# A decoder step on eight cores: the past's softmax in two parts, the first weighed among the key heads

## The chip, the cores and the metric

The kernel runs on the 8 cores of one Trainium2 chip. Every core runs the same program on its share of the tokens, and the cores do not talk to each other. The time is that of the slowest core, in device microseconds: 850.74 us before the change, the median of 3 runs (843.52 to 851.43).

## The reference

One layer of a decoder, for a prompt of 512 tokens and for 8 sample sequences with one new token and 4096 past tokens each. All in fp32, width 2048:

```
z = rmsnorm(h, g_mix) @ w_in            # q, k, v (8 heads x 128) and u, v_g (8 groups x 128)
w = softmax(s1) - lam * softmax(s2)     # two maps of 64 columns per head, ALiBi bias
o = w @ v                               # the sample: over 4096 past keys and its own
h = h + concat(rmsnorm(o), u * chunk_gate(v_g)) @ w_out
h = h + square(relu(rmsnorm(h) @ w_up)) @ w_down
h = h + (p @ w_ple_proj) * sigmoid(rmsnorm(h) @ w_ple_gate);  y = rmsnorm(h)
```

The past of a sample sequence lies in 32 pages of 128 rows of keys and 32 of values, 512 KB a page, found through a page table. A core holds one sample sequence and 64 prompt tokens. What the change touches is the sample's attention over its past.

## The kernel before

The program is written by hand, engine by engine; what stands in an engine's code is its order, and semaphores tie the engines. No planner is at work. The stages, as TensorE (PE) goes through them:

1. Queries and up-gates (`unit`, L710 to L722): 16 products of 2048 x 128 weights.
2. **Key heads** (`keys`, L728 to L745), eight of them. The weights and inputs are split into a high and a low part; VectorE and ScalarE make the parts of a head's weights (`split_key_lo` L1417, `split_key_hi` L1061), two halves a head, into three places in turn. After a head PE computes the scores of the head before it (`scores`, L768) and turns the weights of the one before that (`turn_weights`, L779).
3. Eight gate groups (`unit` again), from slabs of 1 MB.
4. **Sums**: 16 products of the prompt's attention weights with the inputs (`sum_inputs`, L799). Between them stands `weigh` (L822): the probabilities of two pages of the past times their values, four products into one PSUM bank `ps_n`.
5. **Values**: eight products (`unit`, L722), then the wide stage: w_out, w_up, w_down and the gate, 320 pieces of 512 KB of weights, each split by ScalarE (L1184) and VectorE (L1658) and multiplied three times by PE (L991).

**The past's pages.** GpSimd (POOL) fetches 64 pages (`fetch`, L624 to L633) by indirect DMA into a ring of six places: 32 of keys, then 32 of values. A fetch waits until the page that held its place is used: `k_used` for keys, `v_used` for values. VectorE scores a key page in two operations (`score`, L1489 and L1491), one page at one place of a head and two or three at another; it scores 11 pages in heads 0 to 3, four in head 4, three in head 5, four in head 6, three in head 7, seven beside the gate groups. After the last page follow the softmax's steps once: bias and maximum over the rows of a partition (`softmax_max`, L1496 and L1502), PE's transposition of the maxima (`turn_max`), the maximum over partitions (`softmax_max_all`, L1509, L1511), PE's spreading of it (`spread_max`), the subtraction (`softmax_shift`, L1516, L1518), ScalarE's exponents (L1142), the sums (`sum_keys`, L1524).

**SP's queue** fetches all weight slabs, each when its place in SBUF is free. Places of the page ring become weight places when the last value page in them is used (`PAGE_PLACE_ENDS`): then the wide stage's second to fourth slab (OUT0 + 1 to OUT0 + 3 in the code) may be fetched. The three places for split weight halves (`w_hi`, `w_lo`, 12 KB a partition each) stand idle between the last key head and the end of the sums.

## Time and profile before

| | us |
|---|---|
| median of 3 runs | 850.74 |
| the runs | 851.43, 843.52, 850.74 |
| the profiled execution | 846.2 |
| its slowest core, core 1, first to last instruction | 844.3 |
| its fastest core, core 4 | 829.6 |

| engine of core 1 | busy us | share |
|---|---|---|
| PE | 788.7 | 93% |
| DVE (VectorE) | 598.2 | 71% |
| ACT (ScalarE) | 434.7 | 51% |
| POOL (GpSimd) | 120.7 | 14% |

The core moved 257.68 MB at a mean of 305 GB/s. Its chain of waits goes through PE for 44% of the span and through DMA for 32%. The time is the slowest core's, so all times of the trace that follow are core 1's where no other is named. Busy PE counts overlapping products once, and a product's end is modelled, so 93% busy does not say that PE sets the time. Names such as `page` or `w_lo` are the program's tiles, and L822 is line 822 of the kernel.

### The profile page before, as it was taken

Reading aid. Unit: us, or ns where it says so; the run is one execution under the profiler, and the core shown is the slowest. Engines: PE = TensorE matmul, PEld = TensorE weight load, DVE = VectorE, ACT = ScalarE, POOL = GpSimd, SP = SyncE. Lnnn points to the kernel's source line nnn. Section 1 sums busy time; section 2 is a strip of 40 time slices with the busy share of each in tenths; the row PEclk is TensorE's granted clock in tenths of the full one; section 3 lists DMA queues with packets and bytes.
Section 4 is the critical chain, followed back from the end, with each engine's and each line's share of the span. In section 5 each row is a group of like instructions: output and inputs, shape, how many; then the busy total and the mean of one; then the engine's idle time right before and its main releaser. Section 6 shows DMA issues by size and latency. Waiting matters only on the chain.

```text
span 844.3 us, 10657 instructions; the slowest of 8 cores (829.6 to 844.3 us)
## 1 busy us (share of the span) xinstructions
PE 788.7 (93%) x4241; PEld 519.1 (61%) x4241; DVE 598.2 (71%) x684; ACT 434.7 (51%) x520; POOL 120.7 (14%) x114
## 2 busy tenths in 40 slices
PE   4889999999979999899999999999999999999985
PEld 4889999999723369555555555555545555454443
DVE  3533688999511224789888888888878787787886
ACT  2321312112201003578777777777767667676766
POOL 2413432333133400000110111111000000000000
PEclk9989999999999999999999999999999999999998
DMA  8987995569998979999998999999999999999991
GB/s 235 300 271 261 310 291 201 210 213 294 342 334 245 299 275 318 332 330 343 345 330 277 346 337 345 338 338 342 344 342 336 345 343 339 330 347 343 342 335 60
DMA packets 42934, 257.68 MB, mean 305 GB/s; under 512 B 5006, under 2 KB 7182, under 8 KB 16642
## 3 DMA queue, kind: packets, MB, share of 16 engines
q1 hardware_dynamic: 33252, 222.47, 78.5%
q0 software_dynamic: 9632, 34.52, 13.0%
q8 instruction: 34, 0.56, 0.3%
q14 instruction: 16, 0.13, 0.1%
HBM read 255.90 MB, written 1.07 MB: 304 GB/s over the span
## 4 chain that ended last, share of the span: by engine, by line
PE 44%; DMA 32%; DVE 11%; ACT 7%; issue 6%; POOL 0%; SPq 0%; ACTq 0%
PE acc L991 16%; PE acc L722 12%; DMA weight_slot<-wide 8%; DVE w_lo L1658 7%; DMA weight_slot_pages<-wide 6%; PE acc L740 6%; PE acc L799 5%; ACT w_hi L1184 5%; DMA weight_slot_dead<-wide 4%; DMA weight_slot_sums<-wide 4%; DMA page<-cache_v,rows 3%; DMA weight_slot<-w_in 3%; DMA weight_slot_keys<-wide 2%; PE ps_n L822 1%; DMA x_chunk<-x_chunk 1%
## 5 line engine op out<-in xcount | busy, mean ns | idle before, releaser
L1658 DVE TENSOR_TENSOR w_lo<-weight_slot,w_hi 128x1024 fp32r<-128x1024 f32 x128 | 157.5, 1248 | 32.3 <-ACT w_hi L1184 31.2
L991 PE MATMUL acc<-w_hi,in_hi 128*65 128x512 f32 x384 | 153.9, 401 | 12.9 <-DVE w_lo L1658 11.6
L1184 ACT ACTIVATE w_hi<-weight_slot 128x1024 fp32r<-128x1024 f32 x128 | 134.1, 1058 | 51.3 <-DMA weight_slot<-wide 28.2
L991 PE MATMUL acc<-w_hi,in_lo 128*65 128x512 f32 x384 | 151.2, 394 | 0.0
L991 PE MATMUL acc<-w_lo,in_hi 128*65 128x512 f32 x384 | 150.8, 393 | 0.0
L991 PE MATMUL acc<-w_hi,hid_hi 128*65 128x512 f32 x256 | 104.0, 406 | 6.3 <-DVE w_lo L1658 6.0
L722 PE MATMUL acc<-x_chunk,weight_slot 128*128 128x129 f32 x704 | 87.5, 287 | 17.5 <-DMA weight_slot<-w_in 15.9
L991 PE MATMUL acc<-w_lo,hid_hi 128*65 128x512 f32 x256 | 100.7, 394 | 0.0
L991 PE MATMUL acc<-w_hi,hid_lo 128*65 128x512 f32 x256 | 100.7, 393 | 0.0
L722 PEld LDWEIGHTS acc<-x_chunk,weight_slot 128*128 128x128 f32 x704 | 85.8, 203 | 19.6 <-DVE x_chunk L1341 11.0
L991 PEld LDWEIGHTS acc<-w_hi,in_hi 128*65 128x65 f32 x384 | 51.9, 135 | 70.0 <-DVE w_lo L1658 33.2
L1658 DVE TENSOR_TENSOR w_lo<-weight_slot_pages,w_hi 128x1024 fp32r<-128x1024 f32 x60 | 73.3, 1237 | 15.4 <-ACT w_hi L1184 14.7
L1184 ACT ACTIVATE w_hi<-weight_slot_pages 128x1024 fp32r<-128x1024 f32 x60 | 63.0, 1059 | 22.8 <-PE acc L991 13.6
L991 PEld LDWEIGHTS acc<-w_hi,in_lo 128*65 128x65 f32 x384 | 51.9, 135 | 36.8
L991 PEld LDWEIGHTS acc<-w_lo,in_hi 128*65 128x65 f32 x384 | 52.1, 136 | 25.5
L991 PEld LDWEIGHTS acc<-w_hi,hid_hi 128*65 128x65 f32 x256 | 34.5, 135 | 46.7 <-DVE w_lo L1658 22.2
L685 POOL TENSOR_TENSOR relu_sq<-relu 65x512 f32<-65x512 f32 x16 | 23.9, 1495 | 270.7 <-ACT relu L1271 270.7
L1658 DVE TENSOR_TENSOR w_lo<-weight_slot_dead,w_hi 128x1024 fp32r<-128x1024 f32 x44 | 54.3, 1250 | 10.5 <-ACT w_hi L1184 10.2
L1658 DVE TENSOR_TENSOR w_lo<-weight_slot_sums,w_hi 128x1024 fp32r<-128x1024 f32 x42 | 51.9, 1246 | 11.3 <-ACT w_hi L1184 11.0
L1658 DVE TENSOR_TENSOR w_lo<-weight_slot_keys,w_hi 128x1024 fp32r<-128x1024 f32 x42 | 51.2, 1234 | 11.5 <-ACT w_hi L1184 11.0
L1579 DVE TENSOR_SCALAR xv<-acc,gains 128x512 f32<-128x512 f32 x16 | 12.0, 752 | 66.4 <-PE acc L799 61.7
L1184 ACT ACTIVATE w_hi<-weight_slot_dead 128x1024 fp32r<-128x1024 f32 x44 | 46.3, 1061 | 15.5 <-DMA weight_slot_dead<-wide 9.3
(262 smaller groups left out, 1121.6 us busy)
## 6 DMA issues: line engine op xcount, KB each, us to landing
weight_slot<-wide SPq DMA_DIRECT2D x64, 1024.0 KB
weight_slot<-w_in SPq DMA_DIRECT2D x33, 1024.0 KB
weight_slot_pages<-wide SPq DMA_DIRECT2D x30, 1024.0 KB, 16.7
weight_slot_dead<-wide SPq DMA_DIRECT2D x22, 1024.0 KB, 17.5
weight_slot_keys<-wide SPq DMA_DIRECT2D x21, 1024.0 KB, 17.5
weight_slot_sums<-wide SPq DMA_DIRECT2D x21, 1024.0 KB
x_raw<-x_rest SPq DMA_DIRECT2D x4, 770.0 KB, 11.0
weight_slot_keys<-w_in SPq DMA_DIRECT2D x3, 1024.0 KB, 10.1
```

The source lines that it names most:

```text
L685: pool.tensor_tensor(relu_sq[:, j % 2, :], relu[:, j % 2, :], relu[:, j % 2, :], ALU.mult).then_inc(relu_squared, 1)
L722: ins = pe.matmul(acc[:, bank, 0:cols], w[:, k, :], moving(k), start=(k == 0), stop=(k == KT - 1))
L740: ins = pe.matmul(acc[:, bank, 0:b - a], w[:, m % W_RING, at], x[:, k, a:b], start=(k == 0 and w is w_hi and x is x_hi), stop=(k == KT - 1 ...
L799: ins = pe.matmul(acc[:, bank, :], x[:, c, ft % SLAB_K * P:(ft % SLAB_K + 1) * P], wt[:, c, :, :].rearrange("p h n -> p (h n)"), start=(c ...
L822: ins = pe.matmul(ps_n[TILE * j:TILE * (j + 1), :], probs[:, g:g + 2, :].rearrange("p g c -> p (g c)"), page[:, (NPG + page_j) % RING, i * ...
L991: ins = pe.matmul(acc[0:TO, bank, :], x[:, t, :], w[:, (V_PIECES + m) % W_RING, k * BANK:(k + 1) * BANK], start=(m == FIRST_PIECE[e] and k ...
L1184: act.activation(w_hi[:, m_all % W_RING, :], slot[slot_of(s)][:, at:at + PIECE], ACT.Copy).then_inc(whi_done, 1)
L1579: dve.tensor_scalar(xv[:, ft * XV + TO:ft * XV + TO + SEQ], bank, gains[:, G_MIX + ft:G_MIX + ft + 1], None, ALU.mult).then_inc(acc_left, 1)
L1658: dve.tensor_tensor(w_lo[:, m_all % W_RING, :], slot[slot_of(s)][:, at:at + PIECE], w_hi[:, m_all % W_RING, :].bitcast(F32), ALU.subtract) ...
```

## The change

The 32 pages are cut into a first part of 12 and a second of 20, with a running maximum. The first part has its own bias, maximum, transposition, spreading, shift, exponents and sum: these stand in key heads 4 to 6 on VectorE, PE and ScalarE. Its values are weighed into `ps_n` in key heads 5 to 7, one pair of pages in the middle of a head and one at its end. The second part goes where all of it went, into another bank, `ps_o`, from the fifth of the sums on. At the end each part is scaled by the exponent of its own maximum less the common one, and they are added.

Twelve value pages are fetched between the key pages, in the same six places. The second part's values have six places more, `page_more`, which lie over `w_hi` and `w_lo`; so they wait for the last key head, and the first pieces of the wide stage wait for the last `weigh`. OUT0 is issued by SP after the third slab of values, not after the first; the following order is that of before otherwise. VectorE scores three pages in head 4 rather than four, and one more beside the gate groups.

```diff
+RING, MORE = 6, 6
+FIRST_PART = 12
+def page_fetches():
+    order = [(PAGE_K, g) for g in range(16)]
+    for k, v in ((16, 0), (17, 2), (18, None), (19, 4), (20, None), (21, 6), (22, 8), (23, None), (24, 10)):
+        order.append((PAGE_K, k))
+        if v is not None:
+            order += [(PAGE_V, v), (PAGE_V, v + 1)]
+    order += [(PAGE_K, g) for g in range(25, NPG)]
+    order += [(PAGE_V, g) for g in range(FIRST_PART, NPG)]
+    fetches, turn_of_six = [], 0
+    for kind, g in order:
+        if kind == PAGE_V and g >= FIRST_PART and (g - FIRST_PART) % (RING + MORE) < MORE:
+            place = RING + (g - FIRST_PART) % (RING + MORE)
+        else:
+            place = turn_of_six % RING
+            turn_of_six += 1
+        fetches.append((kind, g, place))
+    return fetches
...
-WEIGH_FROM = 2
+WEIGH_FROM = 4
...
+        page_more = top.again().tensor("page_more", [P, MORE, H * QK])
...
-            for s in range(K0, V0 + 1):
+            for s in range(K0, V0 + 3):
                 slab(s)
             slab(OUT0)
-            for s in range(V0 + 1, V0 + 4):
-                slab(s)
+            slab(V0 + 3)
...
+            def fetch(kind, g):
+                before = page_before(kind, g)
+                if before is not None:
+                    pool.wait_ge(k_used if before[0] == PAGE_K else v_used, before[1] + 1)
+                elif page_place(kind, g) >= RING:
+                    pool.wait_ge(group_done, E_GV)
...
                     if k == HALF_K - 1:
                         ins.then_inc(key_half_done, 1)
+                        between()
...
             for h in range(H):
-                keys(h)
+                keys(h, {4: lambda: turn_max(0), 5: weigh_first, 6: weigh_first, 7: weigh_first}.get(h, nothing))
+                if h == 4:
+                    spread_max(0)
                 if h >= 1:
                     scores(h - 1)
                 if h >= 2:
                     turn_weights(h - 2)
+                if h >= 5:
+                    weigh_first()
...
-                        ins = pe.matmul(ps_n[:, 2 * j:2 * j + 2], o_rows[:, c * QK:(c + 1) * QK],
-                                        pick[:, i, 2 * c:2 * c + 2], start=True, stop=True)
+                        for part, bank in enumerate((ps_n, ps_o)):
+                            ins = pe.matmul(bank[:, 2 * j:2 * j + 2], o_rows[:, part, c * QK:(c + 1) * QK],
+                                            pick[:, i, 2 * c:2 * c + 2], start=True, stop=True)
...
+            def exponents_of_pages(part):
+                pages = (slice(0, FIRST_PART), slice(FIRST_PART, NPG))[part]
+                act.wait_ge(shifted, part + 1)
+                act.activation(probs[:, pages, :], probs[:, pages, :], ACT.Exp).then_inc(probs_ready, 1)
...
                     split_key_hi(2 * h + 2)
+                if h == 5:
+                    exponents_of_pages(0)
                 if h >= 2:
                     exponents(h - 2)
...
                 if h >= 1:
                     score_pages(1)
+                if h == 4:
+                    assert scored == FIRST_PART
+                    softmax_max(0)
+                if h == 5:
+                    softmax_shift(0)
...
-                score_pages((3 if h % 2 == 0 else 2) if h >= 1 else 1)
+                score_pages((3 if h in (2, 6) else 2) if h >= 1 else 1)
+                if h == 4:
+                    softmax_max_all(0)
+                if h == 6:
+                    sum_keys(0)
                 keys(h)
```

**VectorE in key head 4.** Before, from the head's first scored page (page 11) on (`s_raw` are the raw scores, `wt` the turned weights, `w_lo` the low parts of the next head's weights):

```order
L1489 TENSOR_TENSOR page<-page,q_all 128x1024
L1491 TENSOR_REDUCE s_raw<-page 128x16
L1479 TENSOR_TENSOR wt<-ps_t,rstd_key 128x4x64
L1417 TENSOR_TENSOR w_lo<-weight_slot_49,w_hi 128x1024
L1469 RECIPROCAL row_r<-row_l 128x1
L1473 TENSOR_SCALAR mix_w<-lam_sel,row_r 128x128
```

VectorE at the same place of the change, to the head's end (`mx_part` are the maxima that PE transposes, `mx_diag` what it spreads):

```order
L1566 TENSOR_TENSOR page<-page,q_all 128x1024
L1568 TENSOR_REDUCE s_raw<-page 128x16
L1578 SCALAR_TENSOR_TENSOR probs<-s_raw,key_bias 128x192
L1586 TENSOR_REDUCE mx_part<-probs 128x16
L1556 TENSOR_TENSOR wt<-ps_t,rstd_key 128x4x64
L1494 TENSOR_TENSOR w_lo<-weight_slot_49,w_hi 128x1024
L1546 RECIPROCAL row_r<-row_l 128x1
L1550 TENSOR_SCALAR mix_w<-lam_sel,row_r 128x128
...
L1595 TENSOR_REDUCE mx_col<-ps_o 16x1
L1597 TENSOR_SCALAR mx_diag<-ident,mx_col 16x16
```

The first part's bias and maxima stand right behind page 11; two more pages are scored where the line of dots is (three before).

**GpSimd's fetches.** Before, behind the small tables, 26 key pages and then the value pages:

```order
L670 DMA w_first<-w_first 128x8
L671 DMA b_first<-b_first 128x8
L633 DMA page<-cache_k,rows 128x1024 x26
L633 DMA page<-cache_v,rows 128x1024 x32
L685 TENSOR_TENSOR relu_sq<-relu 65x512 x16
```

The same place of the change:

```order
L684 DMA page<-cache_k,rows 128x1024 x11
L684 DMA page<-cache_v,rows 128x1024 x2
L684 DMA page<-cache_k,rows 128x1024
L684 DMA page<-cache_v,rows 128x1024 x2
L684 DMA page<-cache_k,rows 128x1024 x2
L684 DMA page<-cache_v,rows 128x1024 x2
...
L684 DMA page<-cache_k,rows 128x1024 x7
L684 DMA page_more<-cache_v,rows 128x1024 x6
L684 DMA page<-cache_v,rows 128x1024 x6
L684 DMA page_more<-cache_v,rows 128x1024 x6
L684 DMA page<-cache_v,rows 128x1024 x2
```

Six pairs of value pages now stand between the key pages. As places and order have it, value page 3 comes into the place of key page 15, value page 5 into that of key page 17, value page 7 into that of key page 19.

**TensorE in key heads 4 to 6** of the change, without the heads' own products (L787, which stand before and behind each row of `ps_o<-ident` and after each head's last `page` row); before, only the L816 and L827 kinds stood there:

```order
L751 MATMUL ps_o<-ident,mx_part 16x128
...
L840 MATMUL ps_o<-mx_diag,ones 128x16
L816 MATMUL ps_s<-k_t,qd 128x512
L827 MATMUL ps_t<-mix_w,pr 128x128 x4
...
L872 MATMUL ps_n<-page,probs 32x512 x4
...
L816 MATMUL ps_s<-k_t,qd 128x512
L827 MATMUL ps_t<-mix_w,pr 128x128 x4
L872 MATMUL ps_n<-page,probs 32x512 x4
```

The maxima's transposition waits in the middle of head 4, a pair of pages is weighed in the middle of head 5, and another at its end.

## Rows read from the trace of the kernel before

**Rows 1.** The cores of the profiled execution: span, mean granted TensorE clock.

```profile
...
core 1: 844.3 us, clock 0.989
...
core 4: 829.6 us, clock 0.995
...
```

**Rows 2.** Core 1 by stage: stretch, busy us, granted clock, DMA share, GB/s.

```profile
...
126.00:168.00 42.00, 41.60 (x334) 39.84 (x333) 37.60 (x51) 8.92 (x15) 12.75 (x11) 1.00 0.59 205
...
168.00:210.00 42.00, 41.71 (x344) 40.10 (x343) 39.48 (x60) 8.60 (x20) 15.20 (x13) 1.00 0.79 255
...
223.00:247.00 24.00, 21.98 (x77) 8.98 (x75) 7.42 (x13) 4.96 (x6) 5.62 (x6) 1.00 1.00 342
...
247.00:260.00 13.00, 9.35 (x30) 3.30 (x30) 2.10 (x3) 0.00 (x0) 3.13 (x4) 0.87 0.86 281
...
260.00:309.00 49.00, 48.66 (x195) 18.47 (x193) 9.16 (x20) 4.01 (x8) 15.59 (x17) 1.00 0.87 275
...
341.00:800.00 459.00, 441.72 (x1907) 243.44 (x1907) 382.08 (x360) 334.00 (x362) 23.92 (x16) 1.00 0.99 337
...
```

**Rows 3.** Waits of SP's DMA queue: total us, times, longest us.

```profile
...
SPq L537 <- DVE w_lo L1658: 416.2, 148, 9.2
...
```

**Rows 4.** Waits of TensorE from 130 to 340 us: total, times, longest.

```profile
...
PE ps_n L822 <- DMA page<-cache_v,rows: 6.0, 3, 3.6
...
```

**Rows 5.** TensorE over the sums and values: start, us, instructions, [idle before].

```profile
...
242.04 1.06 PE L822 MATMUL ps_n<-page,probs 128*32 128x512 f32 x8 [2.02 <-DMA page<-cache_v,rows]
...
250.77 1.06 PE L822 MATMUL ps_n<-page,probs 128*32 128x512 f32 x8 [3.65 <-DMA page<-cache_v,rows]
...
251.77 5.40 PE L799 MATMUL acc<-wt,weight_slot_sums 128*128 128x512 f32 x8
...
258.09 3.70 PE L799 MATMUL acc<-wt,weight_slot_sums 128*128 128x512 f32 x8
...
309.06 3.84 PE L722 MATMUL acc<-xv,weight_slot 128*128 128x130 f32 x32
...
316.31 1.84 PE L947 MATMUL ps_n<-pick,o_rows 128*128 128x2 f32 x16
...
340.83 0.45 PE L991 MATMUL acc<-w_hi,in_hi 128*65 128x512 f32 x1 [0.45 <-DVE o_all L1643]
...
```

**Rows 6.** The same view of core 4: the first wide product.

```profile
...
326.86 0.45 PE L991 MATMUL acc<-w_hi,in_hi 128*65 128x512 f32 x1 [0.45 <-DVE o_all L1643]
...
```

**Rows 7.** TensorE among the key heads, core 1.

```profile
...
137.82 0.48 PE L740 MATMUL acc<-x_hi,w_hi 128*128 128x258 f32 x2
...
149.44 1.02 PE L768 MATMUL ps_s<-k_t,qd 128*128 128x512 f32 x2
...
162.72 1.02 PE L768 MATMUL ps_s<-k_t,qd 128*128 128x512 f32 x2
...
164.14 1.13 PE L779 MATMUL ps_t<-mix_w,pr 128*128 128x128 f32 x8 [0.40 <-DVE mix_w L1473]
...
```

**Rows 8.** VectorE in key head 4 of core 1.

```profile
...
142.23 1.23 DVE L1417 TENSOR_TENSOR w_lo<-weight_slot,w_hi 128x1024 fp32r<-128x1024 f32 x1 [1.27 <-ACT w_hi L1061]
...
144.17 1.22 DVE L1489 TENSOR_TENSOR page<-page,q_all 128x1024 f32<-128x1024 f32 x1
...
146.55 0.41 DVE L1479 TENSOR_TENSOR wt<-ps_t,rstd_key 128x256 f32<-128x256 f32 x1
...
155.97 0.41 DVE L1448 TENSOR_TENSOR k_t<-acc,rstd 128x256 f32<-128x256 f32 x1
...
```

**Rows 9.** VectorE, bias and maxima of all 32 pages.

```profile
...
220.27 0.68 DVE L1496 SCALAR_TENSOR_TENSOR probs<-s_raw,key_bias 128x512 f32<-128x512 f32 x1
...
220.99 1.02 DVE L1502 TENSOR_REDUCE mx_part<-probs 128x16 f32<-128x512 f32 x1
...
```

**Rows 10.** GpSimd's timeline: one page fetch among the key heads.

```profile
...
155.99 0.93 POOL L633 DMA_INDIRECT page<-cache_k,rows  x1 [0.72 <-DVE s_raw L1491]
...
```

**Rows 11.** Core 1 by single us, columns as in Rows 2.

```profile
...
161.00:162.00 1.00, 1.00 (x10) 1.00 (x10) 1.00 (x2) 0.49 (x1) 0.00 (x0) 1.00 0.05 20
...
```

More of the change, by code:

```diff
@@ L125, with page_place, page_landed, page_before @@
 PAGE_SLOT_ENDS = [max(s for s in range(SLABS) if SLOT_OF[s] == SLOT_PAGES + i) for i in range(2)]
-RING = 6
-PAGE_PLACE_ENDS = [max(g for g in range(NPG) if (NPG + g) % RING // 2 == i) for i in range(3)]
+RING, MORE = 6, 6
+PAGE_K, PAGE_V = "k", "v"
+FIRST_PART = 12
[16 more added lines that the diff above has]
+    return fetches
+FETCHES = page_fetches()
+FETCH_OF = {(kind, g): i for i, (kind, g, place) in enumerate(FETCHES)}
+def page_place(kind, g):
+    return FETCHES[FETCH_OF[kind, g]][2]
+def page_landed(kind, g):
+    i = FETCH_OF[kind, g]
+    return 16 * sum(place == FETCHES[i][2] for _, _, place in FETCHES[:i + 1])
+def page_before(kind, g):
+    i = FETCH_OF[kind, g]
+    return next((FETCHES[n][:2] for n in range(i - 1, -1, -1) if FETCHES[n][2] == FETCHES[i][2]), None)
+PAGE_PLACE_ENDS = [max(g for kind, g, place in FETCHES if kind == PAGE_V and place // 2 == i) for i in range(3)]
 E_Q, E_U = 0, H
@@ L365, in build_layer @@
         rstd_key = top.tensor("rstd_key", [P, SEQ // P])
+        small = top.again()
         sumsq = top.tensor("sumsq", [P, T])
+        mx_all, ls_part, d_old, l_sum, o_part = (small.tensor(name, [P, 2, 2 * H]) for name in (
+            "mx_all", "ls_part", "d_old", "l_sum", "o_part"))
+        mx_col, mx_diag = small.tensor("mx_col", [2 * H, 1]), small.tensor("mx_diag", [2 * H, 2 * H])
+        assert small.at <= top.at
         eps = top.tensor("eps", [P, 1])
@@ L443, in build_layer @@
         own_kept = sem("own_kept")
-        page_in = [sem(f"page_in{s}") for s in range(RING)]
+        page_in = [sem(f"page_in{s}") for s in range(RING + MORE)]
         k_times_q, k_used, v_used = sem("k_times_q"), sem("k_used"), sem("v_used")
@@ L492, in build_layer, with page_at @@
         HALF_K = KT // 2
+        def page_at(kind, g):
+            place = page_place(kind, g)
+            return page[:, place, :] if place < RING else page_more[:, place - RING, :]
         def half(i):
@@ L663, in _ @@
             pool.wait_ge(group_done, E_K - 1)
-            for g in range(RING):
-                fetch(t_in["cache_k"], g, g)
+            for kind, g, _ in FETCHES[:RING]:
+                fetch(kind, g)
             for to, name in ((dist, "dist"), (tri, "tri")):
@@ L726, in chunk_cols, with keys @@
                 return x_chunk[:, k, :]
-            def keys(h):
+            def keys(h, between):
                 banks = take_banks(E_K + h)
@@ L1171, in _ @@
             act.wait_ge(w_turned, H)
-            act.activation(o_rows[:, :], ps_n[:, :], ACT.Copy).then_inc(o_copied, 1)
+            for part, bank in enumerate((ps_n, ps_o)):
+                ins = act.activation(o_rows[:, part, :], bank[:, :], ACT.Copy)
+            ins.then_inc(o_copied, 1)
             def split_hi(m):
@@ L1520, in softmax_shift, with sum_keys @@
                                   ).then_inc(shifted, 1)
[L1522 to L1524 removed]
+            def sum_keys(part):
+                pages, _ = pages_of(part)
+                dve.wait_ge(probs_ready, part + 1)
+                dve.tensor_reduce(ls_part[:, part, :], probs[:, pages, :].rearrange("p g c -> p c g"), AX.X, ALU.add
                                   ).then_inc(sum_part, 1)
@@ L1587, in _ @@
             sums_out(1)
[L1588 removed]
+            sum_keys(1)
             dve.wait_ge(gv_summed, 1)
@@ L1600, in after @@
                 dve.wait_ge(merge, steps)
-            for ft in range(WEIGH_FROM, KT):
+            for ft in range(2, KT):
                 sums_out(ft)
@@ L1675, in norm_scale @@
                                          ).then_inc(attn_ready, 1)
+            dve.wait_ge(merge_exp, 2)
+            mstep(dve.tensor_tensor(l_sum[:, :, :], l_sum[:, :, :], d_old[:, :, :], ALU.mult))
+            after()
+            mstep(dve.tensor_tensor(l_sum[:, 0, :], l_sum[:, 0, :], l_sum[:, 1, :], ALU.add))
+            after()
+            mstep(dve.tensor_tensor(l_sum[:, 0, :], l_sum[:, 0, :], d_self[:, :], ALU.add))
+            after()
+            mstep(dve.reciprocal(l_sum[:, 0, :], l_sum[:, 0, :]))
+            after()
             for h in range(H):
@@ L1691, in _ @@
             dve.wait_ge(merge_exp, 2)
-            mstep(dve.tensor_tensor(o_part[:, :], ps_n[:, 0:2 * H], d_old[:, :], ALU.mult))
-            mstep(dve.tensor_tensor(l_sum[:, :], l_sum[:, :], d_old[:, :], ALU.mult))
-            after()
-            mstep(dve.tensor_tensor(l_sum[:, :], l_sum[:, :], d_self[:, :], ALU.add))
+            for part, bank in enumerate((ps_n, ps_o)):
+                mstep(dve.tensor_tensor(o_part[:, part, :], bank[:, 0:2 * H], d_old[:, part, :], ALU.mult))
             mstep(dve.tensor_tensor(d_self[:, :].rearrange("p (h m) -> p h m", m=2),
```

173 lines of the change are left out of this document (90 added, 83 removed).

## The prediction, made blind

> **What bounds the kernel now.** I read the cores first. Core 1 needs 844.3 us, core 4 829.6 [rows 1]; the first product of the wide stage starts at 340.83 on core 1 and at 326.86 on core 4 [rows 5, 6]. 14.0 us late there, 14.7 late at the end: what is lost before the wide stage comes out at the end in full.
>
> The stages say why [rows 2]. From 341 to 800 us the DMA share is 0.99 at 337 GB/s, and SP's queue waits 416 us for VectorE to free a place [rows 3]: a slab is asked for the moment it can be, and the transfers never run dry. PE is busy 442 of 459 us there, so it could give some us, not many. That stage has a fixed amount to move, and starts when the stage ahead of it has released its places. Earlier the transfers have room: share 0.59 from 126 to 168 us and 0.87 from 260 to 309, while PE is busy 41.6 of 42 and 48.7 of 49 us. So **up to the values PE's time decides**, and its only waits of weight are for value pages, 6.0 us in three, 3.6 the longest [rows 4]. The long one costs twice: PE stands until 250.77, and the next eight products take 5.40 us where later ones take 3.70 [rows 5]; the granted clock of 247 to 260 us is 0.87 of full [rows 2], part of it at the lower level of 1.2 GHz, after that standstill. 5.40 - 3.70 = 1.7 us.
>
> **The change, part by part, on core 1.** A head's products of keys take 11.6 us (137.82 to 149.44), the scores and turned weights behind them 1.7, a head 13.3 [rows 7].
>
> *Maxima in head 4.* PE reaches the middle of head 4 at 137.8 + 5.8 = 143.6 and now waits for the maxima of twelve pages. VectorE works on a head later than PE: it finishes page 11, the twelfth, at 146.55, and head 4's keys leave it between 155.6 and 156.4, over 6 us after PE made them [rows 8]. Bias and maxima of all 512 elements took 0.68 + 1.02 us [rows 9]; 192 are between 3/8 of that, 0.6, and all, 1.7. I take 0.8, near the proportional end, since these two grow with elements. PE goes on at 147.4: **3.8 us of standstill** (3.6 to 4.7), as long as the one that cost the clock, so 1.7 more (0 to 1.7). The transposition adds 0.3. At the head's end PE waits for `softmax_max_all`: VectorE has one page less (1.22 + 1.22 less overlap, 2.4 us) and 0.8 + 0.5 more, so it comes at about 154.9; PE, slowed, at 155.2, and needs no wait; at full clock it would wait 1.4. Spreading: 0.2. Head 5 starts at 157.1 and not 151.1: +6.0.
>
> *Weighing in heads 5 to 7.* Six pairs at 1.06 us [rows 5] move from the sums: +6.3 here, -6.3 there. The question is the fetches. A value page is asked for when the key page in its place has been scored. Fetch 155.99 (issue 0.93 us) is the last of its batch, and the transfers fall silent at 161 (share 0.05) [rows 10, 11]: landed 5 us after its start. POOL starts 0.3 us behind VectorE.
> The small steps are those of head 4: between 146.55 and the keys' scaling at 155.6 lie three pages, 7.2, wt 0.35, w_lo 1.2 and the join 0.4 [rows 8].
> - End of head 5: PE is there at 157.1 + 11.6 + 1.05 + 1.7 = 171.4. Value page 3 follows key page 15. VectorE ends head 4 at 155.7, makes w_lo (1.3 wait for w_hi, 1.2), bias and row maximum 0.8, page 14 2.4, the shift of the first part 0.6, wt 0.35: 162.3. Then w_lo's second half: ScalarE, in order, does the pages' exponents, the head's exponents and w_hi, 164.2; w_lo 165.4, join 0.4, page 15: 168.2. Fetch 168.5, landed 173.5: **2.1 us of wait**. Head 6 starts at 174.7 against 165.0.
> - Middle of head 6, PE at 180.5. Value page 5 follows key page 17: page 16 to 170.6, the keys' scaling 0.8, then 3.3 as above and 2.4, 177.1; landed 182.4: **1.9**.
> - End of head 6, PE at 191.0. VectorE's second w_lo waits for w_hi, whose place PE frees in the middle of that head: 180.5 + 1.1 + 1.2 + 0.4, then pages 18 and 19, 4.8: 188.0. Value page 7 lands at 193.3: **2.3**. Head 7 starts at 194.4 against 178.3.
> - Head 7's pairs come in time: their places were freed by PE and by pages 20 and 22.
>
> Sum of the heads: waits 3.8 + 2.1 + 1.9 + 2.3 = 10.1, clock 1.7, pairs 6.3, small products 0.5, less the 0.4 us that PE waited at 164.14 [rows 7]: **+18.2 us**. The three shorter waits are nearest to the one of 2.02 at 242.04 [rows 5], and the granted clock from 223 to 247 us is 1.00 [rows 2]; 0 to 1.7 each, I take 0.
>
> *Sums.* Away go the waits, 6.0, their clock, 1.7, six pairs, 6.3: **-14.0**. New waits I cost at nothing: ten pairs over twelve sums of 3.7 us, twelve places, the first six fetched beside the gate groups. Cover lost: the transfers there are full as it is (share 1.00 at 342 GB/s from 223 to 247 [rows 2]), so a page late by 2 us would cost 2.
>
> *Values and merge.* PE turns both banks: sixteen records for eight products took 1.84 us [rows 5], doubled: **+1.7**. A second copy of a bank on ScalarE and four small VectorE steps lie beside PE's eight products of the values. OUT0 + 1 and OUT0 + 2 are asked for after the twelfth sum, not the fourteenth and fifteenth, since their places' last pages are 21 and 23, not 27 and 29; the transfers had 13% free then, and what the earlier issue moves ahead is at most what was in flight at 309: two thirds of a slab, **-2 us** (0 to -2).
>
> The values start 18.2 - 14.0 = 4.2 us late, the wide stage 5.9; less up to 2: **+5 us**. Against the profiled execution's 846.2 that is 851. The median of the runs, 850.74, lies 4.5 above that execution and the lowest run 2.7 below, so I say **852**.
>
> **The rivals.**
> 1. *The pages land sooner.* Speaks for it: transfers stand at 0.59, and 512 KB at 337 GB/s are 1.6 us; with the 0.93 of the issue 2.5 us is the floor. With 3 us the waits of 2.1, 1.9 and 2.3 shrink to 0.1, 0 and 0.3, 6 us less: -1, 845 to 847. Against: rows 11 show 5, with two pages and a slab ahead. The Trainium skill, "DMA: Bandwidth & Descriptors", section "Anatomy of one DMA — SWDGE (gpsimd) path", has 2.0 us plus the bytes over 436 GB/s; by that a page would take 3.2 us, an estimate near this rival. The trace does not agree with it in that stretch.
> 2. *Every standstill costs the clock.* Then the three short ones add up to 5 us, and each slowed stretch frees VectorE's places later, a loop: +9 to +12, 857. Against: the wait of 2.02, at full clock. The Trainium skill, "TensorE: Matmul & The Clock Gate", section "HAM oscillation", says that waits for data between short bursts throttle the array again and again; by it this rival would be the likelier one. The trace agrees for the wait of 3.65.
> 3. *The other side, faster: VectorE is early enough.* If page 11 is scored by 143.6 and not 146.55, the maxima cost PE nothing and the chain behind starts 5.5 us earlier; waits vanish too as in rival 1. Left: -14.0 + 6.3 + 0.5 + 1.7 - 2 = -7.5, with the 0.4 about -8, 839. It decides at 3 us of VectorE's lag. Against: that lag is over 6 us and grows in heads of four pages, none of which the change takes away before page 11.
> 4. *The wide stage gives the delay back* from PE's 17 us of idle time: 0 to +1. Against: cores 1 and 4.
>
> **Chances.** Forecast (+2 to +8) 0.42; rival 1 0.18; rival 2 and worse 0.22; rival 3 0.12; rival 4 0.06. One per cent, 8.5 us, is about what a measurement of this kernel can tell from no change. Faster by over 1%: about half of rival 3 and, for what I may have missed, some more, 0.13. Slower by over 1%: nearly all of rival 2 and the forecast's upper edge, 0.31. The range: rival 3's 839 left out for its greater part, rival 2 taken in with the runs' spread above: 842 to 863. The forecast's own range is 848 to 856.
>
> **What would show it.** In the changed profile: a wait of PE on `mx_part` of about 3.8 us in head 4, at its middle; three waits on the DMA of values of about 2 us in heads 5 and 6; the gate groups starting 18 us later than before; no wait on pages in the sums; the values starting 4 to 5 us late; the share from 126 to 210 us up from 0.59 and 0.79. I am wrong if the gate groups start under 10 us late (rivals 1, 3), if the clock falls after the short waits (rival 2), if pages of the second part come late beside a full queue in the sums, or if the end is not late by what the wide stage's start is.

## The result, and the profile after

The changed kernel takes 866.81 us (median of 4 runs), the kernel before 851.09 beside it: a ratio of **1.0204**, 95% interval 1.0130 to 1.0279. In some executions, whatever the kernel, cores show a lower granted clock and take some per cent longer; every ratio, difference and stage figure in this document leaves them or those cores out, so a ratio need not be that of the two medians. I had forecast 852 us, with 863 as the upper end. The profiled execution took 867.79.

The cores first, as in [rows 1]:

```profile
...
core 1: 866.0 us, clock 0.977
...
core 4: 850.4 us, clock 0.986
...
```

Core 1 is 21.7 us later than it was. Its first wide product, at 340.83 before [rows 5], comes at 365.32; 24.5 later, so the wide stage gave 2.8 back. I cut the time ahead of it at the first product of each stage and compare durations:

| core 1, us | before | after | difference | forecast |
|---|---|---|---|---|
| eight key heads | 104.3 | 128.6 | +24.3 | +18.2 |
| gate groups | 31.9 | 41.1 | +9.2 | 0 |
| sums | 85.5 | 71.0 | -14.5 | -14.0 |
| values | 31.8 | 36.8 | +5.0 | +1.7 |

These add up to +24.0 against a forecast of +5.9. Core 1 has one of the two longest gate stages; over the eight cores the medians move by +23.0 (heads), +1.6 (gates), -13.6 (sums) and +3.4 (values).

The waits of TensorE over these stages (total, times, longest) answer to [rows 4]:

```profile
PE ps_n L872 <- DMA page<-cache_v,rows: 9.1, 3, 4.8
PE acc L769 <- issue: 4.4, 9, 1.1
PE ps_o L751 <- DVE mx_part L1586: 3.8, 1, 3.8
```

The page waits are now in the heads (L872 is `weigh`, `ps_n` the first part). The maxima's wait, 3.75 us, is there, as forecast. "issue" means that the engine waited for nothing that the profile shows; no such line was forecast.

**Heads.** TensorE's rows for the transposition, the spread and the first four of the six pairs:

```profile
148.24 0.38 PE L751 MATMUL ps_o<-ident,mx_part 128*16 128x128 f32 x1 [3.75 <-DVE mx_part L1586]
...
156.60 0.39 PE L840 MATMUL ps_o<-mx_diag,ones 16*128 16x16 f32 x2
...
164.64 1.06 PE L872 MATMUL ps_n<-page,probs 128*32 128x512 f32 x8
...
175.74 1.06 PE L872 MATMUL ps_n<-page,probs 128*32 128x512 f32 x8 [2.32 <-DMA page<-cache_v,rows]
...
184.67 1.07 PE L872 MATMUL ps_n<-page,probs 128*32 128x512 f32 x8 [1.90 <-DMA page<-cache_v,rows]
...
198.28 1.94 PE L872 MATMUL ps_n<-page,probs 128*32 128x512 f32 x8 [4.84 <-DMA page<-cache_v,rows]
...
```

Waits of 2.32 and 1.90 were forecast at 2.1 and 1.9. The fourth is twice its forecast. GpSimd's rows show why, with the stretches of 6 us beside them (columns as in [rows 2]):

```profile
191.13 1.67 POOL L684 DMA_INDIRECT page<-cache_v,rows  x1 [0.71 <-DVE s_raw L1568]
193.07 0.94 POOL L684 DMA_INDIRECT page<-cache_k,rows  x1 [0.27 <-issue]
```
```profile
144.00:150.00 6.00, 2.25 (x14) 2.04 (x13) 5.83 (x13) 1.76 (x3) 0.93 (x1) 0.73 0.20 75
150.00:156.00 6.00, 6.00 (x38) 6.00 (x38) 5.18 (x7) 0.00 (x0) 2.58 (x2) 0.70 0.79 272
172.00:178.00 6.00, 3.68 (x28) 2.44 (x27) 4.66 (x9) 2.02 (x4) 3.16 (x3) 1.00 0.85 223
184.00:190.00 6.00, 5.33 (x44) 4.52 (x45) 5.43 (x7) 0.43 (x1) 1.25 (x1) 1.00 0.83 288
192.00:198.00 6.00, 1.45 (x10) 1.01 (x8) 5.87 (x12) 1.08 (x3) 4.48 (x5) 1.00 0.79 203
198.00:204.00 6.00, 5.72 (x35) 4.08 (x36) 2.64 (x3) 0.00 (x0) 3.63 (x4) 0.72 1.00 313
```

Page 7's fetch starts at 191.13, 2.8 us later than I had it, and lands at 198.28: 7.1 us, not 5. TensorE itself reaches that pair at 193.44, 2.4 us later than I had it, so the later start explains 0.4 us of the longer wait and the slower landing 2.1. After the waits of 3.75 and 4.84 the granted clock is 0.70 and 0.72; after those of 2.32 and 1.90 it stays at 1.00. From 148.24 to 156.60 full clock would take 6.1 us, so 2.3 are lost; from 198.28 to 206.65, where the next pair stands, 8.4 - 6.9 = 1.5.

Core 1 is not the whole story. On core 2 of the same execution no wait for a page is longer than 2.21 us, and the clock falls behind two of the three:

```profile
183.31 1.93 PE L872 MATMUL ps_n<-page,probs 128*32 128x512 f32 x8 [2.21 <-DMA page<-cache_v,rows]
195.35 1.06 PE L872 MATMUL ps_n<-page,probs 128*32 128x512 f32 x8 [1.83 <-DMA page<-cache_v,rows]
```
```profile
183.00:186.00 3.00, 2.69 (x12) 1.06 (x13) 2.93 (x5) 0.00 (x0) 0.00 (x0) 0.51 0.92 229
196.00:200.00 4.00, 4.00 (x22) 3.65 (x19) 2.99 (x5) 0.00 (x0) 3.02 (x3) 0.59 0.89 249
```

Over the heads of all eight cores, each of the 16 standstills of 3.0 us or more brought the lower clock, and 3 of the 10 of 1.5 to 2.6 us did.

**Gate groups.** The fifth group comes apart:

```profile
233.76 2.15 PE L769 MATMUL acc<-x_chunk,weight_slot_sums 128*128 128x129 f32 x16
236.18 0.27 PE L769 MATMUL acc<-x_chunk,weight_slot_sums 128*128 128x129 f32 x1 [0.26 <-issue]
...
241.36 0.27 PE L769 MATMUL acc<-x_chunk,weight_slot_sums 128*128 128x129 f32 x1 [0.46 <-issue]
...
244.27 13.24 PE L769 MATMUL acc<-x_chunk,weight_slot 128*128 128x129 f32 x96 [1.08 <-issue]
```
```profile
240.00:246.00 6.00, 3.27 (x14) 2.67 (x15) 3.84 (x5) 0.46 (x2) 2.59 (x3) 0.70 0.99 349
246.00:252.00 6.00, 6.00 (x42) 6.00 (x42) 3.05 (x5) 0.46 (x2) 2.01 (x2) 0.73 0.99 334
```

Products now start one or a few at a time, every 0.73 us or twice that, where sixteen took 2.15 just before. Then ninety-six take 13.24 us, which take 10.88 on an even core: the clock is 0.70 and 0.73 from 240 to 252. Meanwhile GpSimd issues thirteen fetches in a row from 224.64 to 242.07. Only cores 1, 2 and 3 show this (41.1, 36.5, 41.4 us of gates); the others take 32.2 to 33.9. On three of these TensorE waits 1.0 to 1.9 us for the second part's maxima.

**Values.** The turning at the merge, now 32 records instead of [rows 5]'s 16, and the unit behind it:

```profile
337.65 0.36 PE L1014 MATMUL ps_o<-pick,o_rows 128*128 128x2 f32 x2
337.87 0.50 PE L1014 MATMUL ps_n<-pick,o_rows 128*128 128x2 f32 x2
...
340.36 5.96 PE L769 MATMUL acc<-xv,weight_slot_sums 128*128 128x130 f32 x32
```
```profile
336.00:342.00 6.00, 6.00 (x38) 6.00 (x38) 0.42 (x3) 4.44 (x5) 0.00 (x0) 0.66 0.97 333
342.00:348.00 6.00, 6.00 (x44) 6.00 (x43) 1.64 (x4) 0.37 (x1) 0.00 (x0) 0.77 0.86 326
```

There is no wait here, and PE shows as busy throughout. Yet the clock falls in the middle of the small products, and the unit behind takes 5.96 us instead of 3.74. It falls so on five of the eight cores; on the other three the stage takes 33.6 us.

### The profile page after: what moved, and what is told of

The parts are those of the page before. It is cut to its first block, busy times and chain, and to the rows that moved or that the text cites. A ratio compares the mean times of both kernels' runs of the same rounds, so it can differ in the third digit from the quotient of the medians.

```text
span 866.0 us, 10710 instructions; the slowest of 8 cores (849.4 to 866.0 us)
## 1 busy us (share of the span) xinstructions
PE 800.0 (92%) x4260; PEld 532.5 (61%) x4260; DVE 600.8 (69%) x695; ACT 436.5 (50%) x522; POOL 122.3 (14%) x114
## 3 DMA queue, kind: packets, MB, share of 16 engines
q0 software_dynamic: 9632, 34.52, 12.8%
## 4 chain that ended last, share of the span: by engine, by line
PE 51%; DMA 24%; DVE 10%; issue 7%; ACT 7%; ACTq 0%; SPq 0%
PE acc L1058 20%; DMA weight_slot<-wide 15%; PE acc L769 13%; PE acc L848 7%; PE acc L787 6%; DVE w_lo L1758 6%; ACT w_hi L1261 5%; DMA weight_slot<-w_in 4%; DMA weight_slot_keys<-wide 2%; DMA weight_slot_pages<-wide 2%; DMA page<-cache_v,rows 1%; PE ps_o L872 1%; ACT w_hi L1128 1%; DVE s_raw L1568 1%; DVE page L1566 1%
## 5 line engine op out<-in xcount | busy, mean ns | idle before, releaser
L769 PE MATMUL acc<-x_chunk,weight_slot 128*128 128x129 f32 x704 | 90.3, 294 | 19.8 <-DMA weight_slot<-w_in 18.7
L769 PEld LDWEIGHTS acc<-x_chunk,weight_slot 128*128 128x128 f32 x704 | 89.1, 209 | 22.8 <-issue 18.6
L787 PE MATMUL acc<-x_hi,w_hi 128*128 128x258 f32 (+1 forms) x256 | 54.2, 294 | 0.0
```

Of the source, the lines that this page charges most:

```text
L769: ins = pe.matmul(acc[:, bank, 0:cols], w[:, k, :], moving(k), start=(k == 0), stop=(k == KT - 1))
L787: ins = pe.matmul(acc[:, bank, 0:b - a], w[:, m % W_RING, at], x[:, k, a:b], start=(k == 0 and w is w_hi and x is x_hi), stop=(k == KT - 1 ...
```

## The experiments

The stage figures below, in us, are from the profiled executions: the median over the cores, with the range where it is wide. All eight cores count, but six in e2, e3 and e11, four in e4 and two in e9. The last column is the ratio to the kernel before on the same chip, with its 95% interval, or, where the runs gave no interval, the difference of the cores' mean spans in us.

| | heads | gates | sums | values | against before |
|---|---|---|---|---|---|
| before | 104.3 | 31.9 | 84.6 (78.3-85.5) | 31.8 | |
| changed | 127.3 (124.6-129.4) | 33.5 (32.2-41.4) | 71.0 (71.0-72.8) | 35.2 (33.6-36.9) | 1.0204 (1.013-1.028) |
| e1 later | 114.5 (112.8-117.8) | 40.4 (37.7-42.4) | 71.0 (71.0-74.0) | 35.2 (35.2-36.9) | +12.0 us |
| e2 hold | 127.0 (125.1-128.8) | 32.1 (31.8-37.1) | 71.1 (71.0-73.7) | 36.0 (33.6-36.9) | 1.0192 (1.009-1.029) |
| e3 split | 124.7 (124.0-127.8) | 33.4 (32.8-41.8) | 71.1 | 33.6 (33.6-34.3) | 1.0204 (1.008-1.033) |
| e4 places only | 104.3 | 32.7 (31.9-38.3) | 81.4 (77.5-84.2) | 31.8 | 1.0002 (0.993-1.007) |
| e5 combo | 116.7 (112.7-118.2) | 40.3 (39.2-42.4) | 71.0 | 33.6 (33.6-34.6) | +10.3 us |
| e6 six | 118.2 (115.7-123.0) | 31.7 | 74.3 | 33.6 (33.6-35.0) | 1.0079 (1.005-1.010) |
| e7 spaced | 128.5 (124.2-130.7) | 32.5 (31.8-35.4) | 71.6 (71.1-72.8) | 35.2 (33.6-36.9) | 1.0176 (1.015-1.020) |
| e8 no places | 127.3 (124.3-129.7) | 33.0 (31.8-34.6) | 71.1 (71.0-73.7) | 35.2 (33.6-36.9) | 1.0220 (1.019-1.025) |
| e9 six early | 115.5 | 31.7 | 74.3 | 33.7 | +2.8 us |
| e10 six order | 113.9 (111.5-114.4) | 31.7 | 74.3 | 33.6 (33.6-34.3) | +1.2 us |
| e11 six ring | 113.9 (113.6-114.7) | 31.7 | 75.5 (74.9-76.0) | 33.8 (33.6-34.8) | +2.9 us |
| e12 repaired | 129.0 (127.7-130.9) | 33.4 (32.0-35.0) | 71.1 (71.1-73.9) | 33.6 (33.6-34.3) | 1.0219 (1.014-1.030) |
| **e13 six, paired** | **108.1** (108.1-109.7) | 31.7 | 74.3 | 33.6 (33.6-34.0) | **0.9952 (0.993-0.997)** |

### e1: the first part later

```diff
-                keys(h, {4: lambda: turn_max(0), 5: weigh_first, 6: weigh_first, 7: weigh_first}.get(h, nothing))
-                if h == 4:
-                    spread_max(0)
+                keys(h, {5: lambda: spread_max(0), 6: weigh_first, 7: weigh_first}.get(h, nothing))
...
+                if h == 4:
+                    turn_max(0)
...
                 if g == 0:
                     scores(H - 1)
+                    weigh_first()
```

> The changed kernel with its first part half a head and more later: the first part's maxima are turned at the end of head 4, the spread stands in the middle of head 5, and the six weigh pairs stand at the end of head 5, in the middle and at the end of heads 6 and 7 and after gate group 0. If the head stage's 24 us are standstills of TensorE (3.75 for the maxima, 2.3, 1.9 and 4.8 for value pages) and the clock lost after them, all of these go and only the weigh pairs are left: key heads 110 to 113 us instead of 124 to 129, core 1's wide products 14 to 18 us earlier, the whole about 851 us. If instead the weigh pairs themselves, or the value pages' transfers beside the key heads, make the heads long, the heads stay above 120 us. By the second theory that value pages land 7 us after their issue whatever is asked, half a head (about 6.6 us) is enough for pages 5 and 7 and leaves at most 1 us of wait.

The maxima's wait is gone, and 12.8 us of the heads. Value pages are still late, though: their places come free half a head later too, so their fetches move with them. On core 1 one wait of 3.82 us is left, the clock behind it 0.77 and 0.66; core 0 waits 2.2 and 0.5 in the heads at full clock, and 4.0 at the pair in the gate groups. The gates now take 38 to 42 us on every core, by waits for pages and for VectorE. On cores 5 and 7 the profile calls the longest of them "issue" (3.60 and 5.92 us), but it ends where VectorE's `mix_w` does, as the named waits of other cores do (6.74 on core 3). On core 7:

```profile
223.37 0.52 DVE L1551 TENSOR_SCALAR mix_w<-lam_sel,row_r 128x128 f32<-128x128 f32 x1
224.04 2.05 PE L827 MATMUL ps_t<-mix_w,pr 128*128 128x128 f32 x8 [5.92 <-issue]
```

Only 2.6 us on core 5 are like the changed kernel's. Half a head later moved part of the standstill rather than removing it, and the whole, 856.1 us in the median, stayed above the 851 that I expected.

### e2: the fetches held until the gates are done

```diff
-                    pool.wait_ge(group_done, E_GV)
+                    pool.wait_ge(group_done, E_X)
```

> The changed kernel, but the fetches into the six new places wait until all gate groups are done, and not the first part's groups alone. If the long gate stage of some cores (41.1 us on core 1, 41.4 on core 3, 36.5 on core 2, where 31.9 was usual) comes from the twelve fetches that POOL issues back to back beside it, the gates take 32 to 34 us on every core and core 1 ends some 7 to 9 us earlier, at about 858 to 860 us, while the sums may wait for pages again (up to 3 us). If it comes from something else in the change, the gates stay at 36 us and more on two or three cores, and the time is that of the changed kernel.

The "issue" waits are 0.0 on all eight cores. Two of the six cores counted have gates over 32.4 us, and each of them has another wait instead, 3.7 and 5.1 us for the second part's maxima (VectorE, `mx_part`), which I had not counted. On core 3:

```profile
232.52 10.88 PE L769 MATMUL acc<-x_chunk,weight_slot 128*128 128x129 f32 x96
248.51 0.38 PE L751 MATMUL ps_s<-ident,mx_part 128*16 128x128 f32 x1 [5.10 <-DVE mx_part L1586]
```

The time did not follow: 863.8 us in the median against an expected 858 to 860, at nearly the changed kernel's ratio.

### e3: the two parts' sums turned apart

```diff
-                        for part, bank in enumerate((ps_n, ps_o)):
+                if h in (1, 2):
+                    part, bank = ((0, ps_n), (1, ps_o))[h - 1]
```

> The changed kernel with the sixteen small products that turn the second part's sums after value unit 1 as before, and the sixteen that turn the first part's after unit 2. If thirty-two of them in a row cost the clock (it was 0.66 in the 6 us that hold their end and 0.77 in the next), the value stage takes 33.5 to 34 us on all cores instead of 33.6 to 36.9, 3 us less on core 1, and the whole is 2 to 3 us below the changed kernel. If the clock fell there for another reason, the stage stays at 35 to 37 us on the same number of cores.

The values take 33.6 us, with 34.0 and 34.3 on two cores. On core 0 there are two blocks of 1.84 us, so the stage is 1.8 us longer than before the change, near the forecast of 1.7:

```profile
322.50 1.84 PE L1015 MATMUL ps_n<-pick,o_rows 128*128 128x2 f32 x16
324.20 3.82 PE L769 MATMUL acc<-xv,weight_slot_sums 128*128 128x130 f32 x32
328.08 1.84 PE L1015 MATMUL ps_o<-pick,o_rows 128*128 128x2 f32 x16
```

The kernel's whole time did not show the 2 us; the interval, 1.008 to 1.033, is too wide for that.

### e4: the kernel before with twelve places

```diff
+RING, MORE = 6, 6
...
+        page_more = top.again().tensor("page_more", [P, MORE, H * QK])
...
+                if before is None:
+                    if place_of(n) >= RING:
+                        pool.wait_ge(group_done, E_GV)
...
-                    act.wait_ge(group_done, E_GV)
+                    act.wait_ge(v_used, NPG)
```

> The kernel before, softmax in one part as there, with the change's six further places for pages of values over the wide ring alone (fetched once the gate groups of the first part are done), twelve places in all. The theory that the sums waited for pages only: key heads 104.3 us, sums 77 to 79 us on every core instead of 78.3 to 85.5, the values 31.8 us, the wide products of core 1 6 to 7 us earlier, the whole 844 to 846 us and so 5 to 7 us below before. If the twelve fetches in a row stretch the gate groups, the gates take 36 to 41 us on some cores and the gain is gone: 849 to 853 us. The rival that earlier pages are hidden behind another wait (softmax of the last head) leaves 851 us.

No gain in the whole, and a surprise in how: on core 2 a pair still waits 2.3 us for a page with twelve places, and the stage takes 81.5 us. These two stretches of core 2 show what was short:

```profile
218.00:246.00 28.00, 25.72 (x84) 10.16 (x83) 8.77 (x15) 4.96 (x6) 7.49 (x8) 0.94 0.99 344
246.00:276.00 30.00, 30.00 (x114) 10.88 (x113) 5.72 (x12) 2.14 (x3) 11.23 (x12) 1.00 0.99 327
```

Transfers at share 0.99: room for a page is little use when there is no transfer for it. The sums' median is 3.2 us below that of before, but the ranges lie over one another (77.5 to 84.2, 78.3 to 85.5), so this run does not say that the places gave nothing. The kernel also has the gates' stalls, on cores 4 and 5 (33.5 and 38.3 us), with softmax in one part. So they do not need the first part.

### e5: e1, e2 and e3 together

> The changed kernel with the three edits together: first part half a head and more later, the fetches into the new places held until the gate groups are done, and the two parts' sums turned after different value units. If the three are independent: key heads 113 to 118 us (two waits for value pages of 1 to 4 us are left), gates 33 us (one weigh pair in them) on nearly all cores, sums 71 to 74 us, values 33.6 us, wide products some 17 us earlier than in the changed kernel, and a time of 846 to 851 us, level with the kernel before. If holding the fetches makes the sums wait (the maxima's wait of 3.7 to 5.1 us on two cores before), 852 to 856 us.

The values and sums came as expected; the gates did not (39.2 to 42.4 us). There is no "issue" here. TensorE waits for VectorE (`mix_w`), 7.0 us on core 0, and VectorE there for key pages:

```profile
DVE page L1569 <- DMA page<-cache_k,rows: 16.8, 7, 4.0
```

Seven waits, 16.8 us, from 180 to 243. The fetch of key page 25, the first one that VectorE waits for beside the gate groups (2.88 us), had stood 5.51 us for a weigh pair to free its place. The three edits are not independent, because e1's cost is passed on through the shared six places. I had expected 846 to 851 us; the one execution that counts took 856.75.

### e6: a first part of six pages

```diff
-FIRST_PART = 12
+FIRST_PART = 6
...
-                keys(h, {4: lambda: turn_max(0), 5: weigh_first, 6: weigh_first, 7: weigh_first}.get(h, nothing))
+                keys(h, {4: lambda: turn_max(0), 5: weigh_first}.get(h, nothing))
...
-                if h >= 5:
+                if h in (5, 6):
                     weigh_first()
```

with value pages 6 to 11 out of the row between the key pages, `softmax_max(0)` of VectorE in head 3 instead of 4, and e2's and e3's edits.

> The changed kernel with a first part of six pages and not twelve: three weigh pairs beside heads 5 and 6, its maxima taken half a head to a head earlier (VectorE has the six pages by head 3), twenty-six pages beside the sums in twelve places, fetches into the new places held until the gate groups are done, the two parts' sums turned apart. The theory that the head stage pays for value pages that share six places with key pages: the maxima's 3.75 us wait and the waits for pages 5 and 7 vanish, the wait for page 3 (2.3 us) stays, key heads 110 to 113 us; gates 32; sums 71 + 3.2 for three more pairs; values 33.6; together 247 to 250 us against 253.5 before, so 843 to 848 us. The rival that twenty-six pages are too many for the transfers beside the sums, as thirty-two were before (83 to 85 us of sums): sums at 78 us or more, and 850 us or more.

Sums of 74.3 us on all cores: through twelve places twenty-six pages are as easily fed as twenty. The gates are 31.7 everywhere. But the heads are at 118 us, since the wait has moved from the transposition to the spread: 4.6 us on core 0 for `mx_diag`, which VectorE makes only after head 4's last page. I had expected heads of 110 to 113 us and 843 to 848 us in all; it took 852.25.

### e7: the fetches one gate group apart

```diff
-                    pool.wait_ge(group_done, E_GV)
+                    pool.wait_ge(group_done, E_GV + 1 + page_place(kind, g) - RING)
```

> The changed kernel, but each of the six fetches into a new place waits for one more gate group (3.6 us apart), so that as many fetches start in the gate stage, only not one behind the other every 1.2 us. If the stalls of TensorE in the gate groups come from an unbroken row of twelve fetches or so, the gates take 32 to 33 us on every core; if from the number of page transfers in flight beside the slabs, they stay at 36 us and more on some cores. The rest as in the changed kernel (heads 125 to 129, sums 71, values 34 to 37), so about 858 to 861 us by the first and 866 us by the second.

"issue" is 0.2 us at most on any core. The gates over 32.5 us that are left have waits for the second part's maxima, 0.6 to 3.4. In the changed kernel, e1, e3 and e4, where the fetches come in an unbroken row, 8 of the 26 cores counted show 1.2 to 5.6 us of such "issue"; with the fetches held, spaced or without the new places (e2, e5 to e13) none of 70 does. One core of e12 has 1.5 us called "issue" at the maxima's transposition, where it ends with VectorE's `mx_part`.

### e8: the change without the new places

```diff
-RING, MORE = 6, 6
+RING, MORE = 6, 0
```

> The changed kernel without the six new places: softmax in two parts with twelve pages weighed in the heads, all pages through the ring of six places. If the first part alone takes the load from the sums, they are near 71 us here too and the new places do nothing; if the places are needed, each pair of the last twenty pages is fetched only when a place of six falls free and the sums wait as before, 77 to 81 us. The gates, with at most six fetches in a row, take 32 us on all cores by the theory of the fetch burst. So 858 to 860 us by the first, 862 to 868 us by the second.

The sums take 71.0 us through six places, on core 0 without one wait, at a share of 0.79:

```profile
237.00:308.00 71.00, 71.00 (x247) 28.84 (x245) 18.43 (x38) 8.84 (x14) 13.11 (x14) 1.00 0.79 269
```

Before the change the same stage ran at 0.90 on core 1, with page waits. So the waits end, but for 0.9 us on core 4, without the new places, with twelve pages fewer to move in the stage. Two more things differ from the kernel before, that weighing starts two sums later and that OUT0 is asked for later; no run takes them apart from the number of pages, but e11, with the same two and 26 pages, has short page waits again. The time, 863.2 us in the median, fell where I had put the other theory's (862 to 868), and the interval only just touches e7's: a small cost of doing without the places is not excluded.

### e9 to e11: six pages, the maxima earlier

From e6, e9 turns the maxima at the end of head 3 and reduces them at VectorE's start of head 4. e10 also fetches value pages 0 to 3 one key page earlier. e11 is e9 without new places.

```diff
-                keys(h, {4: lambda: turn_max(0), 5: weigh_first}.get(h, nothing))
+                keys(h, {5: weigh_first}.get(h, nothing))
+                if h == 3:
+                    turn_max(0)
```

> The kernel with a first part of six pages (e6), its maxima turned at the end of head 3 instead of in the middle of head 4, and VectorE's reduction of them taken before the second and third page of head 4 instead of behind them, so that TensorE's spread at the end of head 4 finds them. If the 4.6 to 5.4 us wait at the spread and the clock lost behind it were what is left of the head stage's price, heads fall from 116 to 123 us to 110 to 112 us (three weigh pairs, one wait of 1.9 us for page 3), and the time to 844 to 847 us, level with the kernel before or just below it. If the earlier start only moves TensorE into waits for the value pages, heads stay at 114 us or more and the time at 849 us or more.

> As e9, and the four fetches of value pages 0 to 3 stand one key page earlier in the row of fetches. If page 3's wait came from its place in the row, it goes and heads are 1.5 to 3 us shorter than in e9 (108 to 110 us). If key pages are now late for VectorE, the waits for mix_w or for w_lo grow and heads are as long as in e9 or longer.

> As e9 without the six new places: twenty-six pages beside the sums through six places. In e8, where twenty pages went through six places, the sums took 71 us as with twelve places. If six places are enough whatever the number of pages, sums take 74.3 us as in e6 and the time is that of e9. If the transfers of twenty-six pages are too many for six places, the sums wait 2 to 6 us for pages, as before the change, and the time is 2 to 8 us above e9.

The spread's wait is gone in all three, and one appears where no theory had it: TensorE reaches the first pair 3.5 us before ScalarE has the exponents (up to 4.0 in e11), and in e10 the clock falls behind it on seven cores (0.90 and 0.81 in two stretches of 6 us on core 4). On core 0 the same 3.55 us left it at 1.00, and the heads take 111.5 us instead of 113.9. So the heads stay above the 108 to 112 us that I expected of e9 and e10. Page 3's wait (1.4 us on core 4 in e9) is 0 in e10, so it did come from its place in the row, and no `mix_w` wait came with it. e11's sums take 75.5 us against 74.3: with twenty-six pages the new places are worth 1.2 us.

### e12: the changed kernel with e3 and e7

> The changed kernel with both of the costs taken out that the prediction had at nothing or too low and that single edits removed: the fetches into the new places one gate group apart, and the two parts' sums turned after different value units. What stays is the head stage with its twelve pages. If the three costs are independent: heads 124 to 131 us, gates 32 to 35, sums 71 to 72, values 33.6 on all cores, and a time of 857 to 860 us, 1.3 to 1.8% above the kernel before on the same chip. If the gates' stalls were a matter of chance and not of the spacing, gates of 36 us and more come back on some cores and the time is 863 us or more.

The stages came as expected. The ratio, 1.0219, did not: I had put it at 1.013 to 1.018, and e7 measured 1.0176. The intervals of the two overlap; what follows the first wide product took 505.9 us in e12's execution and 501.0 in the changed kernel's, on different chips. Whether the two repairs together gain anything in the total stays open.

### e13: no standstill left in the heads

```diff
-                keys(h, {5: weigh_first}.get(h, nothing))
+                keys(h, nothing)
...
-                if h in (5, 6):
-                    weigh_first()
+                for _ in range({5: 2, 6: 1}.get(h, 0)):
+                    weigh_first()
```

(from e10: the first two pairs at the end of head 5, the third at the end of head 6)

> As e10, with no weigh pair in the middle of head 5: the first two pairs stand together at the end of head 5, the third at the end of head 6 as before. In e10 TensorE stood 3.5 us in the middle of head 5 for ScalarE's exponents and the clock fell behind it (0.90 and 0.81 in two stretches of 6 us). If what a first part costs the key heads is its standstills and their clock and nothing else, the heads now take 104.3 + 3 x 1.06 + 0.5 = 108 us, 5 us less than e10's 113 to 114, and the end comes 3 to 5 us earlier than e10's against the kernel before, that is 2 to 4 us below the kernel before. If VectorE and the transfers bound the heads as well (key pages held up by value pages in six shared places), the heads stay at 112 us or more and the time is level with or above the kernel before.

The heads take 108.1 us on six of eight cores, where 104.3 + 3.2 + 0.5 = 108.0 was expected, and the granted clock is 1.00 throughout the heads on all eight. These are all waits of TensorE on the slowest core, core 3, from 90 to 330 us:

```profile
PE ps_t L827 <- DVE mix_w L1554: 0.3, 1, 0.3
PE acc L787 <- issue: 0.3, 1, 0.3
```

**0.9952 (0.9933 to 0.9971): half a per cent below the kernel before**, with the interval clear of 1; 844.05 us against 847.51 in the medians. The cores' mean span, 836.4 against 840.2, says the same. It is a small gain, under the one per cent that the prediction gave as what a measurement can well tell. Its heads, gates, sums and values take 247.9 us, 4.7 less than before; 3.8 of it arrives.

## Why the prediction was wrong, step by step

- **What bounds the kernel: right.** A late wide stage came out at the end nearly in full: 24.5 us late at its start, 21.7 at the end of core 1.
- **Sums, -14.0: right** (-14.5), for a reason half right. I had put the absence of page waits down to twelve places and to the ten pairs alike. e8 shows that twenty pages come in time through six places as well.
- **Heads, +18.2, was +24.3: the mechanism right, two terms too small.** The waits are 12.8 us and not 10.1; nearly all of the difference is page 7's, whose landing I put at 5 us. That was one page's time in a stretch about to fall silent [rows 10, 11]; this one left 7.1 us between start and landing. The clock took 3.8 us, not 1.7: 2.3 at the maxima, 1.5 after page 7's wait. The last 1.3 us are small steps, none over 0.3 us, where the key products are interrupted. Over the eight cores' medians this is the term that missed by most (+23.0), and it decides the time: with the gates' and the values' costs taken away, one at a time or both, the ratio stays at 1.018 to 1.022 (e2, e3, e7, e12); with shorter heads as well it falls to 1.008 (e6) and 0.995 (e13). e13 settles, for three pairs, what kind of cost it is. With no standstill a pair in the heads costs what it saves in the sums. Whether six pairs can be placed so was not tried.
- **Rival 2, every standstill costs the clock: half right, and my 0 for the short ones was luck on core 1.** There the two short ones (2.32, 1.90) cost nothing, but on core 2 waits of 2.21 and 1.83 did, and on core 4 one of 2.36. A part of the 1.7 us belonged in the sum for each. I had also read the Trainium skill, "TensorE: Matmul & The Clock Gate", section "HAM oscillation", too widely: the waits that it tells of are of about 3 to 5 us. The trace agrees for those, as all 16 standstills of 3.0 us or more in these heads brought the lower clock.
- **Gate groups at nothing, +9.2: wrong.** I let the fetches go unpriced because their transfers lie beside other work. On core 1 it is the term that missed by most. The cost is to TensorE itself, on some cores only, and goes with the unbroken row (e2, e7). The second part's maxima, another new wait there, cost up to 5.1 us where they come late.
- **Values, +1.7, was +5.0: the count right (e3, +1.8), the clock left out.** I took the small products for work; 3.2 us were lost to the clock during and behind them.
- **The other side.** Rival 3 said that with VectorE early enough the change gives -7.5 or -8. Six pages of e13 do that, and three pairs gave -4.7 up to the wide stage; with twelve pages it was not reached in any run. The range ended at 863, 4 us short: the gate groups and the values had single values, with no upper bound.

## What to carry to other kernels

Work moved from a stage with full transfers into one with room pays only if it never makes the bounding engine stand. Take a piece small enough that its data is there, and put its consumer where that is so. Extra buffers brought little here, 1.2 us in the sums at 26 pages and nothing that shows at 20; and when buffers are shared, a later consumer makes a later fetch. Give each term costed at nothing an upper bound.

## What the runs showed of the hardware that was not expected

- A row of thirteen indirect fetches issued by GpSimd without a pause goes with TensorE's products coming one or a few at a time every 0.73 us, waiting for nothing that the profile shows: 8 of 26 cores with such rows, none of 70 without. How one reaches the other was not found; that it is the supply of instructions is only a guess.
- Thirty-two products of two columns in a row brought the granted clock to 0.66 and 0.77 with PE busy 6.00 of 6.00 us; it fell in this stage on 32 of 38 cores (changed, e1, e2, e7, e8). With sixteen and sixteen, a unit apart, it stayed at 1.00 on all 54 (e3, e5, e6, e9 to e13). The Trainium skill, "TensorE: Matmul & The Clock Gate", section "HAM oscillation", tells of throttling by waits for data; this loss came without one.
- Standstills of 1.5 to 2.6 us lowered the clock on some cores and not on others of the same execution (3 of 10 in the changed kernel's heads). One of 3.55 us left it at 1.00 on one core of e10, and lowered it on the other seven.
- A page fetch that took 5 us from start to landing in a quiet stretch took 7.1 with three more issued within 4.4 us behind it.
